# Rotary keys of cached pages stored features-first and loaded page by page from SyncE

## The diff under test

The host stores `cache_kpeT` as one block per page of 128 partitions by 64 numbers: partitions 0 to 63 hold the 64 features of the even tokens, 64 to 127 those of the odd ones. SyncE reads each page number from the tile `pages` into a register and issues one transfer of 32 KB (128 rows of 256 bytes) per page, 8 per chunk and 256 in all. They land in the same `kp` buffers and count on semaphores of their own. The scores read them there directly. Rotary keys are no longer turned or copied to `kt`: a round has 32 transposes in eight groups. The GpSimd gather of rotary keys is gone; the latents' gather now takes tokens in the order of that layout. The last two `wo` loads are issued behind the 256 page transfers.

```diff
-ORDER = (4, 9, 0, 2, 5, 7, 1, 3, 6, 8)
+ORDER = (0, 2, 4, 6, 1, 3, 5, 7)
+NG = len(ORDER)
+ROWS = PAGE // RPC
+PPC = PAGES // CPS
...
+            def rotary_keys(j):
+                if j < 2:
+                    sp.wait_ge(mm, PROJ[NH - 1] + 1)
+                elif j < 4:
+                    sp.wait_ge(qa_mm, 1)
+                elif j < CB:
+                    sp.wait_ge(pv_mm, NH)
+                else:
+                    sp.wait_ge(ks_mm, (j - CB) // 2 + 1)
+                b, k = j // CPS, j % CPS
+                for g in range(PPC):
+                    page = sp.value_load(pages[b:b + 1, PPC * k + g:PPC * k + g + 1], min_val=0, max_val=cache_kpeT.shape[0] - 1)
+                    sp.dma_start(rotaries(j).rearrange("p (g c) -> p g c", g=PPC)[:, g, :],
+                                 cache_kpeT[bass.ds(page, 1), :, :].rearrange("n p c -> (n p) c")).then_inc(k_in[j % CB], 16)
...
-            for n in range(units[U_WO].block, len(blocks)):
+            for n in range(units[U_WO].block, units[U_WO].block + 2):
+                load(n)
+            for j in range(NCH):
+                rotary_keys(j)
+            for n in range(units[U_WO].block + 2, len(blocks)):
                 load(n)
...
-                pf.indirect_dma_start(rotaries(j), None, kk, bass.IndirectOffsetOnAxis(ap=at, axis=0)
-                                      ).then_inc(c_in[j % CB], 16)
...
-                    j, k = 2 * i + g // 5, g % 5
-                    if k == 4:
-                        pe.wait_ge(c_in[j % CB], 32 * (j // CB + 1))
-                    n = 10 * i + o
+                    j, k = 2 * i + g // 4, g % 4
+                    if k == 0:
+                        pe.wait_ge(c_in[j % CB], 16 * (j // CB + 1))
+                    n = NG * i + o
...
-                        a = (rotaries(j)[:, 2 * q * ROPE:2 * (q + 1) * ROPE] if k == 4 else
-                             latents(j)[:, (2 * q + k // 2) * KL + (k % 2) * P:(2 * q + k // 2) * KL + (k % 2 + 1) * P])
+                        a = latents(j)[:, (2 * q + k // 2) * KL + (k % 2) * P:(2 * q + k // 2) * KL + (k % 2 + 1) * P]
...
             def rotary_scores(i):
                 b = i // SPB
-                pe.wait_ge(kt_act, 5 * i + 1)
-                pe.wait_ge(kt_dve, 5 * i + 1)
                 if i > 0:
                     pe.wait_ge(ks_exp, i)
                 for s in range(SETS):
-                    cols = slice((s % 2) * SK // 2, (s % 2 + 1) * SK // 2)
+                    j = 2 * i + s // 2
+                    if s % 2 == 0:
+                        pe.wait_ge(k_in[j % CB], 16 * PPC * (j // CB + 1))
                     for par in range(2):
                         rows_ = slice(ROPE * par, ROPE * (par + 1))
-                        tf.matmul(ps[NS * s:NS * (s + 1), 3 + par, 0:SK // 2], qs[rows_, KC + par, b, :], kt[rows_, ORDER.index(5 * (s // 2) + 4), cols],
-                                  start=True, stop=False)
+                        turned_keys = rotaries(j)[rows_, :].rearrange("p (g q s) -> p q g s", g=PPC, s=ROWS)[:, 2 * (s % 2):2 * (s % 2) + 2]
+                        tf.matmul(ps[NS * s:NS * (s + 1), 3 + par, 0:SK // 2].rearrange("p (q g s) -> p q g s", q=2, s=ROWS), qs[rows_, KC + par, b, :],
+                                  turned_keys, start=True, stop=False)
```

More of the change, by code:

```diff
@@ L188, in plan, with decoder_program @@
     return units, blocks
-def decoder_program(nc, xT, hist, vecs, diags, cons, rope_tab, rows0, page_table, cache_ckv, cache_kpe, w_pw1, w_pw2, w_up, w_down,
+def decoder_program(nc, xT, hist, vecs, diags, cons, rope_tab, rows0, page_rows, page_table, cache_ckv, cache_kpeT, w_pw1, w_pw2, w_up, w_down,
                     w_dkv, w_kr, w_dq, w_uq, w_qr, w_uk, w_ukT, w_uv, w_o,
@@ L233, in decoder_program @@
         rows = sb("rows", [P, NB, CPS], I32)
-        pt, r0 = sb("pt", [P, NB], I32), sb("r0", [P, CPS], I32)
+        r0 = sb("r0", [P, CPS], I32)
+        pages = sb("pages", [NB, PAGES], I32)
         tap_mem = ExitStack()
@@ L347, in decoder_program @@
         c_in = [sem(f"c_in{i}") for i in range(CB)]
+        k_in = [sem(f"k_in{i}") for i in range(CB)]
+        s_pages = sem("s_pages")
         kt_mm, kt_act, kt_dve = sem("kt_mm"), sem("kt_act"), sem("kt_dve")
@@ L550, in _ @@
             sp.dma_start(vec[:, VEC["w_dw"]:NVEC], vecs[:, VEC["w_dw"]:NVEC]).then_inc(s_wdw, 16)
-            sp.dma_start(pt[:, :], page_table).then_inc(s_idx, 16)
+            sp.dma_start(rows[:, :, :], page_rows).then_inc(s_idx, 16)
             sp.dma_start(r0[:, :], rows0).then_inc(s_idx, 16)
+            sp.dma_start(pages[:, :], page_table).then_inc(s_pages, 16)
             load(2)
@@ L563, in _ @@
                 load(n)
+                if n == MB[0]:
+                    sp.wait_ge(s_pages, 16)
             sp.wait_ge(s_out, 32)
@@ L644, in _ @@
             pool.wait_ge(s_idx, 32)
-            for k in range(CPS):
-                pf.tensor_scalar(rows[:, :, k], pt[:, :], float(PAGE // RPC), None, ALU.mult).then_inc(pool_at, 1)
-            pool.wait_ge(pool_at, CPS)
+            pf.tensor_scalar(rows[:, :, :], rows[:, :, :], float(ROWS), None, ALU.mult).then_inc(pool_at, 1)
+            pool.wait_ge(pool_at, 1)
             for b in range(NB):
@@ L668, in _ @@
             ck = cache_ckv.rearrange("n (s r) l -> (n s) (r l)", r=RPC)
-            kk = cache_kpe.rearrange("n (s r) l -> (n s) (r l)", r=RPC)
             def gather(j):
@@ L682, in _ @@
                 if u == UK[NH - 1]:
-                    pool.wait_ge(pool_at, CPS + NB)
+                    pool.wait_ge(pool_at, 1 + NB)
                     pool.wait_ge(mm, PROJ[NH - 1] + 1)
@@ L969, in keys @@
                 for g in groups:
-                    act.wait_ge(kt_mm, 10 * i + g + 1)
-                    af.activation(kt[:, g, :], keys_at(10 * i + g), ACT.Copy).then_inc(kt_act, 1)
+                    act.wait_ge(kt_mm, NG * i + g + 1)
+                    af.activation(kt[:, g, :], keys_at(NG * i + g), ACT.Copy).then_inc(kt_act, 1)
             def softmax():
@@ L1042, in _ @@
                               accum_out=stn[:, n, 1:2]).then_inc(n_exp, 1)
-            keys(0, (4, 6))
+            keys(0, (4,))
             act.wait_ge(n_pt, 1)
             af.activation(pn[:, :, :].rearrange("p a b -> p (a b)"), ps[0:NS, 5, 0:2 * P], ACT.Copy).then_inc(n_out, 1)
-            keys(0, (8,))
+            keys(0, (6,))
             for i in range(NSC):
@@ L1050, in _ @@
                               accum_out=st[:, i % SETS, 1:2]).then_inc(ks_exp, 1)
-                keys(i + 1, (0, 2, 4, 6))
+                keys(i + 1, (0, 2, 4))
                 if i > SPB and i % SPB == 1:
                     folded_out(i // SPB - 1)
-                keys(i + 1, (8,))
+                keys(i + 1, (6,))
                 probs_out(i)
@@ L1551, in keys @@
                 for g in groups:
-                    dve.wait_ge(kt_mm, 10 * i + g + 1)
-                    df.tensor_copy(kt[:, g, :], keys_at(10 * i + g)).then_inc(kt_dve, 1)
+                    dve.wait_ge(kt_mm, NG * i + g + 1)
+                    df.tensor_copy(kt[:, g, :], keys_at(NG * i + g)).then_inc(kt_dve, 1)
             def prob(i):
@@ L1645, in _ @@
             df.tensor_reduce(stn[:, :, 0], sn[:, :, :], AX.X, ALU.max).then_inc(n_max, 2)
-            keys(0, (3, 5, 7, 9))
+            keys(0, (3, 5, 7))
             for i in range(NSC):
@@ L1656, in _ @@
                     weighted_sum(i // SPB - 1)
-                keys(i + 1, (1, 3, 5, 7, 9))
+                keys(i + 1, (1, 3, 5, 7))
                 if i > 0:
@@ L2046, in rotary_scores @@
                 for s in range(SETS):
-                    cols = slice((s % 2) * SK // 2, (s % 2 + 1) * SK // 2)
+                    j = 2 * i + s // 2
+                    if s % 2 == 0:
+                        pe.wait_ge(k_in[j % CB], 16 * PPC * (j // CB + 1))
                     for par in range(2):
                         rows_ = slice(ROPE * par, ROPE * (par + 1))
-                        tf.matmul(ps[NS * s:NS * (s + 1), 3 + par, 0:SK // 2], qs[rows_, KC + par, b, :], kt[rows_, ORDER.index(5 * (s // 2) + 4), cols],
-                                  start=True, stop=False)
+                        turned_keys = rotaries(j)[rows_, :].rearrange("p (g q s) -> p q g s", g=PPC, s=ROWS)[:, 2 * (s % 2):2 * (s % 2) + 2]
+                        tf.matmul(ps[NS * s:NS * (s + 1), 3 + par, 0:SK // 2].rearrange("p (q g s) -> p q g s", q=2, s=ROWS), qs[rows_, KC + par, b, :],
+                                  turned_keys, start=True, stop=False)
             def latent_scores(i, c):
                 b = i // SPB
-                pe.wait_ge(kt_act, 5 * i + (3, 5)[c])
-                pe.wait_ge(kt_dve, 5 * i + (3, 5)[c])
+                pe.wait_ge(kt_act, 4 * i + (2, 4)[c])
+                pe.wait_ge(kt_dve, 4 * i + (2, 4)[c])
                 for par in range(2):
@@ L2059, in latent_scores @@
                         cols = slice((s % 2) * SK // 2, (s % 2 + 1) * SK // 2)
```

(21 more changed lines are left out.)

## What the kernel has to compute

```python
def one(args):
    ql, qp, cn, kn, pages = args
    cp = cache_ckv[pages].reshape(-1, KV_LORA)          # 4096 x 256 latents
    kp = cache_kpe[pages].reshape(-1, QK_ROPE_DIM)      # 4096 x 64 rotary keys
    s_past = (jnp.einsum('thl,pl->htp', ql, cp) + jnp.einsum('thr,pr->htp', qp, kp)) * ATTN_SCALE
    s_new = (jnp.einsum('thl,sl->hts', ql, cn) + jnp.einsum('thr,sr->hts', qp, kn)) * ATTN_SCALE
    s_new = jnp.where(causal, s_new, -jnp.inf)
    p = jax.nn.softmax(jnp.concatenate([s_past, s_new], axis=-1), axis=-1)
    return jnp.einsum('htp,pl->thl', p[..., :n_past], cp) + jnp.einsum('hts,sl->thl', p[..., n_past:], cn)
```

## Baseline

| | |
|---|---|
| time, median of 2 runs | 1360.14 us (1359.71 to 1360.58) |
| span of the profiled execution | 1357.2 us |
| PE busy | 1334.4 us (98%) |
| DVE, ACT, POOL busy | 812.9, 601.0, 718.6 us |
| stretch 776 to 923 us (the rounds): PE busy | 146.90 of 147.00 us |
| same stretch: DVE, ACT busy | 99.91, 69.34 us |
| same stretch: granted clock, DMA share, GB/s | 1.00, 0.72, 269 |
| indirect gathers of latents, of rotary keys | 32 and 32, 6.2 and 5.6 us to landing |

### One profiled run, no edit

The page is one execution under the profiler, slowest core; times in us unless marked ns, Lnnn a source line. Parts: engine busy times, 40 slices in busy tenths (PEclk is TensorE's granted clock), DMA queues, the critical chain, the costliest instruction groups (busy, mean ns, idle before and its releaser), DMA issues.

```text
span 1357.2 us, 26983 instructions
## 1 busy us (share of the span) xinstructions
PE 1334.4 (98%) x11390; PEld 1256.3 (93%) x11390; DVE 812.9 (60%) x1246; ACT 601.0 (44%) x1021; POOL 718.6 (53%) x502
## 2 busy tenths in 40 slices
PE   7999999999999999999999999999999999999998
PEld 6877599999999999999999977778999999999997
DVE  6688867564646362767666666665675454555534
ACT  5211446444444343444666644543464434343432
POOL 3322333587888885444222443420438888887831
PEclk9999999999999999999999999999999999999999
DMA  6654312232222223332111588760222322222221
GB/s 256 182 160 133 121 63 92 82 106 95 94 95 94 94 94 138 135 102 68 37 36 55 186 311 301 271 237 23 74 92 94 94 94 94 94 94 94 94 94 66
DMA packets 108359, 160.79 MB, mean 118 GB/s; under 512 B 7696, under 2 KB 93968, under 8 KB 102992
## 3 DMA queue, kind: packets, MB, share of 16 engines
q1 hardware_dynamic: 100688, 116.57, 26.9%
q0 software_dynamic: 7168, 41.95, 8.2%
q10 hardware_dynamic: 384, 0.55, 0.2%
HBM read 146.28 MB, written 4.03 MB: 111 GB/s over the span
## 4 chain that ended last, share of the span: by engine, by line
PE 95%; DVE 2%; ACT 1%; DMA 1%; POOL 0%; issue 0%; SPq 0%; DVEq 0%; ACTq 0%; POOLq 0%
PE ps L1739 34%; PE ps L1875 21%; PE ps L1863 19%; PE ps L2007 5%; PE ps L1777 3%; PE ps L2060 2%; PE ps L2104 2%; PE ps L2179 1%; PE ps L2050 1%; PE ps L1790 1%; DMA kp<-cache_kpe,rows 1%; PE ps L2095 1%; PE ps L2114 0%; PE ps L2121 0%; DMA x<-xT 0%; ACT xh L740 0%
## 5 line engine op out<-in xcount | busy, mean ns | idle before, releaser
L601 POOL TENSOR_TENSOR wl<-raw,wh 128x512 fp32r<-128x512 f32 (+2 forms) x249 | 430.6, 1731 | 423.7 <-ACT wh L732 423.5
L732 ACT ACTIVATE wh<-raw 128x512 fp32r<-128x512 f32 (+2 forms) x253 | 192.4, 762 | 355.1 <-PE ps L1739 188.5
L601 POOL TENSOR_TENSOR wl<-wuv,wh 128x512 fp32r<-128x512 f32 x104 | 134.4, 1304 | 46.0 <-ACT wh L732 46.0
L1875 PE MATMUL ps<-mh,wh 128*128 128x272 f32 x768 | 158.6, 288 | 0.0
L1875 PE MATMUL ps<-mh,wl 128*128 128x272 f32 x768 | 158.6, 288 | 0.0
L1875 PE MATMUL ps<-ml,wh 128*128 128x272 f32 x768 | 158.3, 288 | 0.0
L1739 PE MATMUL ps<-xh,wh 128*128 128x272 f32 x704 | 148.1, 292 | 10.2 <-DVE xl L1114 10.0
L1739 PE MATMUL ps<-xh,wl 128*128 128x272 f32 x704 | 145.4, 289 | 0.0
L1739 PE MATMUL ps<-xl,wh 128*128 128x272 f32 x704 | 145.1, 288 | 0.0
L1739 PEld LDWEIGHTS ps<-xh,wh 128*128 128x128 f32 x704 | 110.5, 189 | 15.1 <-POOL wl L601 10.0
L1875 PEld LDWEIGHTS ps<-ml,wh 128*128 128x128 f32 x768 | 120.4, 188 | 0.0
(11 more groups left out here) (320 smaller groups left out, 3000.7 us busy)
## 6 DMA issues: line engine op xcount, KB each, us to landing
raw<-w_up SPq DMA_DIRECT2D x32, 1024.0 KB, 5.4
raw<-w_down SPq DMA_DIRECT2D x32, 1024.0 KB, 5.1
raw<-w_pw SPq DMA_DIRECT2D x11, 1024.0 KB, 5.8
shifted<-ext SPq DMA_DIRECT2D x96, 66.5 KB, 2.0
raw<-w_o SPq DMA_DIRECT2D x4, 1024.0 KB, 5.1
raw<-w_dq SPq DMA_DIRECT2D x3, 1024.0 KB, 6.4
raw<-w_uq SPq DMA_DIRECT2D x4, 768.0 KB, 4.5
diag<-diags SPq DMA_DIRECT2D x6, 384.0 KB, 5.4
```

What stands on the lines that cost most here:

```text
L601: pf.tensor_tensor(weight(wl, u), weight_raw(u), f32(weight(wh, u)), ALU.subtract).then_inc(w_lo, 1)
L732: af.activation(weight(wh, u), weight_raw(u), ACT.Copy).then_inc(w_hi, 1)
L1875: m = tf.matmul(acc_of(u)[:, h, :], w[:, k, :], a[:, k0 + k, h * HALF:(h + 1) * HALF], start=(k0 == 0 and k == 0 and n == 0), stop=(k0 > 0 ...
```

## Forecast, written ahead of the run

The prediction took SyncE's serial page reads and issues as the new bound: 759 us before the loads, 282 for pages, 2 to land, 438 behind the last rotary scores and 3 from span to time give 1484 us, range 1343 to 1590.

## Timing with the edit

Run time went up by 10.1%.

The changed kernel took 1497.4 us (1497.3 to 1497.51, 2 runs) against 1360.14 us: a ratio of 1.1008, 95% interval 1.0987 to 1.1028, 10% slower. It was forecast as slower, at 1484 us.

A forecast was written before the change was run, and what follows sets the result against it.

The forecast's parts named there:

- TensorE is the bound of the rounds, and the transposes' 14.5 us are saved on its path: In the rounds, TensorE is busy without a gap; removing 128 transposes of rotary keys at 0.113 us each saves 14.5 us.
- About 1.1 us a page on SyncE: Page number read plus issue on SyncE, the read as long as an issue: 282 us for 256 pages, taken as likeliest.
- A register load of about 0.6 us: The skill's floor for SyncE's page number read; with a 0.66 us issue, 1.26 us a page and about 1526 us.
- SyncE becomes the bound above about 0.57 us a page: In the rounds, SyncE's page work exceeds the 145 us left to TensorE without the transposes above 0.57 us a page.
- If the read were free, 0.37 to 0.66 us a page would be left: On SyncE, a page number read costing nothing leaves only the issue, 95 to 169 us in all for 256 pages.
- The rival outcome of 1345 us: Read and issue stay under 0.57 us, SyncE keeps up, only the transposes' saving is left; chance of within 2% 0.22.
- The sum: Whole kernel: 759 us to the last query projection's end, 282 pages, 2 landing, 438 after, 3 span to time: 1484 us.

## Review

### Why the prediction was right, and where its terms were off

The main cause of the 10% is SyncE. Its instructions for 256 pages run one after another at 1.13 us each, 288 us, in a stage for which TensorE needed 160 us before. With constant page numbers in place of the reads (so that other pages' keys were loaded), and the same 256 transfers of the same size, the kernel took 1360.3 us instead of 1497.4 us. Two milder cuts moved in step: a read for every second page only gave 1420.8 us, a read without the arithmetic and the assertion for its range 1418.7 us, both at 0.84 us a page. The second of them loads the right pages. SyncE did not wait for free buffers: through the page transfers of the changed kernel it waited for TensorE once, ahead of the first read.

- *TensorE is the bound of the rounds, and the transposes' 14.5 us are saved on its path.* This held, but could only be seen where SyncE was out of the way. With one transfer per chunk of 8 pages and constant page numbers, the kernel took 1347.9 us, 11.8 us less than the 1359.75 us of the kernel before beside it; TensorE was busy for 134.9 of 135 us. From the start of the transfers to the last rotary scores that run's trace has 145.4 us (761.4 to 906.8), where the kernel before had 159.5 us from its last query projection: 14.1 us saved in the stage, of which 2.1 us are lost ahead of it. In the changed kernel this saving lies inside TensorE's waits for keys and shortens nothing.
- *About 1.1 us a page on SyncE.* The sum was right: 1.10 us in the chain, 1.13 us on average. Its split was wrong, and the two errors cancelled, which was luck. The forecast took 0.37 to 0.66 us for the issue, from other transfers, and a read as long as an issue; doubled that is 0.74 to 1.32 us, and 1.1 us was a choice within it. Measured, the issue is 0.34 us, and all that goes before it, with the gaps, 0.76 us. The load itself is only 0.27 us of that; range arithmetic, assertion, address arithmetic and gaps are the larger part. Without the range the page took 0.80 us and the kernel 1418.7 us.
- *A register load of about 0.6 us.* The forecast gave, apart from its sum, 1526 us (its terms add up to 1525) from a floor of about 0.6 us for a register load (the Trainium skill, DMA: Bandwidth & Descriptors, Latency and other measured facts). The trace does not agree for this read: the load's record has a minimum of 0.262 us and a median of 0.270 us. The measurement decides.
- *SyncE becomes the bound above about 0.57 us a page.* The runs on either side agree. At 0.60 us a page, with constant page numbers, TensorE still waited 8.1 us for keys. With 32 issues in place of 256 it waited for none.
- *If the read were free, 0.37 to 0.66 us a page would be left.* The measured 0.60 us lies within this. The rival outcome of 1345 us needed the lower end; without the reads the time was 1360 us. A later expectation, of 0.38 us from the issue's own length, failed: the same issue stretched to a median of 0.442 us and up to 1.719 us when the issues came closer together.
- *The sum: 759 us to SyncE's start, 282 us of pages, 2 us to land, 438 us behind them and 3 us from span to time, 1484 us.* The 13 us that were missing: 4 from stages ahead that ended later (763.2 us against 759.3 us, cause open in part); 7 from the pages and their landing (291.0 us from the first read to the last rotary scores, for 284), mainly 1.13 us instead of 1.10 us a page; 3 from what follows (441.5 us for 438), mostly the last scores and values, which ran at the lower clock level after TensorE's waits (3.57 us against 1.86 us for the latent scores, granted clock 0.50); less 1, as the time of an execution is 1.8 us above its span and not 3.

The lower clock is a consequence and, but for some 2 us at the end, not a second cause. With one transfer per chunk TensorE did not wait, and the granted clock of the rounds was 1.00 instead of 0.79; in the changed kernel SyncE's instructions, which set the pace, waited for no slower matmul. That the small rows bound the rounds through the DMA engines is refuted for constant page numbers: with one transfer per chunk, rows of 256 bytes and of 2 KB took 1347.9 and 1348.2 us.

What stays open is why an issue stretches when issues follow closely. A smaller number of transfers removed the wait. The rows may have a part in it: in the runs with one transfer per chunk, an issue of 1,024 rows of 256 bytes took a median of 0.688 us and up to 7.548 us, one of 128 rows of 2 KB with the same bytes 0.386 us and up to 0.912 us. Whether the number of rows, the queue or the competing gathers stretched the page issues was not told apart; 256 transfers with large rows were not run.

### What to carry to other kernels

Count the transfers that a stage asks of one queue and multiply by the whole sequence per transfer: load, range and address arithmetic, issue, gaps. That was 1.13 us here, three times the issue, and it is compared with the stage's time as the bound engine leaves it (0.57 us a page here). A layout that saves work on the bound engine is worth its saving only if its data can be asked for in time: here 32 transfers gave 0.9% back, 256 with constant addresses nothing, and 256 with register addresses cost 10%. The runs with constant addresses load other pages' keys, so they give a time and not a usable kernel; no run shows the right pages in few transfers.

### What was not expected of the hardware

- Register work around a load costs more than the load: 0.27 us for the load; 0.15 us for the range arithmetic, 0.09 us for the assertion and the address, and gaps of mostly 0.03 to 0.06 us between the instructions, 0.49 us in all.
- The same issue of 128 rows of 256 bytes took 0.338 us with 1.1 us between starts, and a median of 0.442 us, at most 1.719 us, when nothing stood between the issues and the DMA share was 0.89.
- A DMA share of 0.93 was no bound in the rounds: TensorE was busy for 134.90 of 135 us beside it. At the same bytes, rows of 256 bytes instead of 2 KB raised the share from 0.83 to 0.93.
